# Dense blocks routed and their gate cells built inside the prompt steps; gathered rows moved behind them into the dense products

## The chip, the cores and the metric

One Trainium2 chip (trn2), one of its cores. The metric is device time in microseconds (us) of one execution of the whole kernel; the median of three runs before the change is 2382.33 us (2382.0 to 2384.28). All data are 32-bit floats.

## What is computed

One layer of a hybrid backbone: a mixer (long convolution beside retention), then a layer of product-key experts, on 128 prompt tokens and 512 latent tokens of width 1024. The change touches the expert layer alone. Cut to what matters:

```python
def _peer(h, w_q, sub_keys, u_tab, v_tab):                 # 8 heads, 16 experts each, 16384 experts
    q = (hf @ w_q).reshape(T, 8, 2, 128)
    s = jnp.einsum('thpd,hpkd->thpk', q, sub_keys)         # 128 + 128 half-key scores per head
    v1, i1 = lax.top_k(s[:, :, 0], 16)
    v2, i2 = lax.top_k(s[:, :, 1], 16)
    cand = (v1[..., :, None] + v2[..., None, :]).reshape(T, 8, 256)
    cidx = (i1[..., :, None] * 128 + i2[..., None, :]).reshape(T, 8, 256)
    top_s, pos = lax.top_k(cand, 16)
    idx = jnp.take_along_axis(cidx, pos, axis=-1)          # 128 experts per token
    gates = jax.nn.softmax(top_s, axis=-1)
    a = jax.nn.gelu(jnp.einsum('td,tkd->tk', x, u_tab[idx]))
    return jnp.einsum('tk,tkd->td', gates * a, v_tab[idx])
```

## The kernel before, in words

The 640 tokens are five blocks of 128 (tokens on the partitions): block 0 is the prompt, blocks 1 to 4 are latent. Three ways of applying the experts run side by side.

- **Prompt (block 0), gathered.** For each of its 128 expert columns one indirect DMA of POOL brings a row of `peer_u` for every token (128 x 1024 floats, 524,288 bytes) and another a row of `peer_v`. DVE takes the dot product with the token (`prompt_dots`, L1426), ACT turns the gated weight into a diagonal matrix (L914), and PE adds diagonal times row into a bank (`prompt_row`, L1872); every eight rows DVE adds the two banks to the sum (`prompt_sum`, L1437).
- **Latent blocks 1 and 2, gathered.** 256 row steps: the dot is again DVE's (L1499), and the weighted sum as well (L1516), 16 steps behind the dot. There are five slots for `u` rows and five for `v` rows.
- **Latent blocks 3 and 4, dense.** A matrix of gates over all 16384 experts is built from one-hot products: DVE makes two one-hot tiles per token (L1546, L1547), PE multiplies them (L1927), ACT copies four tokens' cells to a stage (L959), SP stores the stage to DRAM (`cells`). Then 64 pairs stream all of `peer_ut` and `peer_v` (two 1 MB tiles a pair, and 1 MB of cells every fourth pair) through PE: `before_gelu` (L1939) two pairs ahead, ACT's gelu (L970), DVE's product with the cells (L1560), and the product with `v` (L1953).

Routing turns scores into indices and gates: DVE finds the best eight, then the next eight of each half (L1330 to L1344), forms the 256 pairs (L1357), takes the best sixteen of them, and reads the keys out with one-hot products (`pick`, L1363 to L1367). I call the work on four (block, head) rows a *slice*; the latent blocks need eight of them.

The order is written out by hand. Each engine has one program, and semaphores join them.

1. *The prompt loop*, 18 steps (DVE L1446, PE L1884, ACT L906, POOL L672). A step is eight prompt rows: dots on DVE for step i, PE's rows for step i-1. Beside them PE makes one query product (eight calls of 128x512, L1892) and its scores (L1899) a step, and DVE routes one slice of all four latent blocks (one head) in two steps. POOL alternates a `u` gather of this step with a `v` gather of the step before, in order.
2. *The build*, 64 groups of four tokens (DVE L1541, PE L1922, ACT L953), each with one row step of the gathered blocks beside it.
3. *The dense pairs* (DVE L1552, PE L1945, ACT L966, SP L601), with the other 208 row steps spread evenly, 3.25 a pair.

## Time and profile before

| what | us |
|---|---|
| median of three runs | 2382.33 |
| the profiled execution | 2387.16 |
| its span | 2385.3 |
| PE busy in the span | 2032.9 (85%) |
| DVE busy | 1565.3 (66%) |
| POOL busy | 937.1 (39%) |
| ACT busy | 277.4 (12%) |
| moved by DMA | 657.24 MB, 276 GB/s over the span |

The profile is of one execution; times inside it count from the start of its span. The span lies 1.9 us under that execution's own time, and the execution 4.8 us over the median of the three runs. The page names for each engine its busy time, cuts the span into 40 slices, and follows back the chain of work that ended last.

### The profile page before, as it was taken

The page shows a single profiled execution, that of the slowest core. Times are in us where ns is not written, and L with a number is a line of the kernel's source. Part 1 is how long each engine was busy: PE and PEld are TensorE (multiplying, and loading weights), DVE is VectorE, ACT ScalarE, POOL GpSimd, SP SyncE. Part 2 cuts the span into 40 slices and gives each one's busy share as a digit, 9 for nine tenths or more (in the row PEclk, how much of TensorE's full clock was granted, in tenths as well). Part 3 has the DMA queues.
Part 4 walks back from the last instruction along what each step waited for, and adds up shares of the span by engine and source line. Part 5 has one row for each costly group of instructions (what it writes and reads, how often), then busy time and mean ns, then how long its engine had stood idle before and what let it go on. Part 6 is the DMA issues. An engine that isn't in the chain of part 4 may idle for free.

```text
span 2385.3 us, 19492 instructions
## 1 busy us (share of the span) xinstructions
PE 2032.9 (85%) x6566; PEld 1190.3 (50%) x6566; DVE 1565.3 (66%) x3418; ACT 277.4 (12%) x604; POOL 937.1 (39%) x811
## 2 busy tenths in 40 slices
PE   6999898668887998998565557999999999999996
PEld 2443654223643443443254445566666666666663
DVE  1485522674157999999899994646655555665545
ACT  2101221101112211111121110000000000000000
POOL 1000000000002767767356664545555555555531
PEclk9999998889898999999755558999999999999998
DMA  7145311002615999998688889999999999999983
GB/s 277 58 176 193 120 36 36 0 0 96 209 61 171 339 356 374 342 345 320 228 297 318 307 310 360 408 383 408 409 408 408 408 395 393 388 409 409 408 324 133
DMA packets 192754, 657.24 MB, mean 276 GB/s; under 512 B 16143, under 2 KB 32730, under 8 KB 183120
## 3 DMA queue, kind: packets, MB, share of 16 engines
q0 software_dynamic: 114672, 418.94, 46.9%
q1 hardware_dynamic: 77984, 237.06, 26.1%
q8 instruction: 53, 0.87, 0.1%
q14 instruction: 45, 0.37, 0.0%
HBM read 635.97 MB, written 19.97 MB: 275 GB/s over the span
## 4 chain that ended last, share of the span: by engine, by line
PE 37%; DVE 28%; DMA 9%; issue 2%; ACT 1%; SPq 0%; DVEq 0%; ACTq 0%; PEldq 0%
PE bank L1939 16%; PE bank L1953 15%; DMA W<-in_peer_ut 8%; PE bank L1588 4%; DVE RA L1426 4%; DVE RA L1499 3%; DVE HA L1547 3%; DVE TA L1516 2%; DVE W L1426 2%; DVE HA L1546 2%; DVE TA L1333 1%; DVE TA L1344 1%; DVE DA L1336 1%; PE bank L1844 1%; DVE TA L1341 1%
## 5 line engine op out<-in xcount | busy, mean ns | idle before, releaser
L701 POOL DMA_INDIRECT RA<-in_peer_u,RA x256 | 379.5, 1482 | 435.2 <-DVE sml L1499 380.5
L1939 PE MATMUL bank<-RA,W 128*128 128x256 f32 x2048 | 462.3, 385 | 37.6 <-DMA W<-in_peer_ut 37.5
L1939 PEld LDWEIGHTS bank<-RA,W 128*128 128x128 f32 x2048 | 394.0, 193 | 124.0 <-issue 36.6
L1953 PE MATMUL bank<-W,HA 128*128 128x512 f32 x1024 | 449.6, 592 | 0.0
L1516 DVE SCALAR_TENSOR_TENSOR TA<-RA,row_gates,TA 128x1024 f32<-128x1024 f32 x254 | 327.1, 1288 | 1.7
L1499 DVE CUSTOM_DVE_ANT_0 RA<-RA,HA 128x1024 f32<-128x1024 f32 x256 | 311.9, 1218 | 0.1
L1953 PEld LDWEIGHTS bank<-W,HA 128*128 128x128 f32 x1024 | 194.6, 190 | 218.5 <-issue 215.3
L701 POOL DMA_INDIRECT RA<-in_peer_v,RA x256 | 249.3, 974 | 118.9 <-issue 77.1
L1927 PE MATMUL bank<-HA 128*128 128x128 f32 x512 | 138.5, 452 | 116.8 <-DVE HA L1547 116.8
L1927 PEld LDWEIGHTS bank<-HA 128*128 128x128 f32 x512 | 119.7, 312 | 135.7 <-DVE HA L1547 126.9
L682 POOL DMA_INDIRECT RA<-in_peer_u,RA x86 | 103.4, 1202 | 206.6 <-DVE RA L1380 121.5
L1588 PE MATMUL bank<-W,HA 128*128 128x512 f32 x320 | 141.2, 602 | 5.3 <-ACT HA L747 5.3
L1892 PE MATMUL bank<-RA,W 128*128 128x512 f32 x240 | 124.8, 617 | 3.9 <-PE bank L1872 3.9
L659 POOL DMA_DIRECT2D TA<-in_hy_norm_g x1 | 0.6, 560 | 277.3 <-DVE HA L1267 277.3
L1560 DVE TENSOR_TENSOR HA<-DA 128x512 f32<-128x512 f32 x21 | 14.6, 694 | 140.4 <-PE bank L1953 116.3
L1588 PE MATMUL bank<-HA,W 128*128 128x128 f32 (+1 forms) x384 | 106.6, 436 | 0.0
L1426 DVE CUSTOM_DVE_ANT_0 RA<-RA,HA 128x1024 f32<-128x1024 f32 x86 | 102.1, 1223 | 2.5 <-DMA RA<-in_peer_u,RA 1.4
L1872 PE MATMUL bank<-DA 128*128 128x512 f32 x176 | 85.8, 618 | 20.7 <-ACT DA L914 10.2
L1588 PEld LDWEIGHTS bank<-W,HA 128*128 128x128 f32 x320 | 61.2, 193 | 82.9 <-issue 77.5
L1560 DVE TENSOR_TENSOR HA<-DA,TA 128x512 f32<-128x512 f32 x22 | 15.2, 693 | 132.1 <-PE bank L1953 132.1
L1588 PE MATMUL bank<-W,TA 128*128 128x512 f32 x160 | 80.3, 666 | 13.3 <-ACT TA L711 12.5
L1872 PE MATMUL bank<-W,DA 128*128 128x512 f32 x168 | 80.9, 610 | 12.0 <-DVEq L1441 5.6
(300 smaller groups left out, 2304.9 us busy)
## 6 DMA issues: line engine op xcount, KB each, us to landing
W<-in_peer_ut SPq DMA_DIRECT2D x64, 1024.0 KB, 12.3
W<-in_peer_v SPq DMA_DIRECT2D x64, 1024.0 KB, 9.0
W<-in_w_ada SPq DMA_DIRECT2D x12, 2048.0 KB, 9.3
W<-in_peer_wq SPq DMA_DIRECT2D x8, 2048.0 KB, 11.2
cells<-W SPq DMA_DIRECT2D x8, 2048.0 KB, 9.5
W<-in_w_in SPq DMA_DIRECT2D x7, 2048.0 KB, 13.0
W<-in_w_out SPq DMA_DIRECT2D x4, 2048.0 KB, 9.0
DA<-cells SPq DMA_DIRECT2D x8, 1024.0 KB, 20.4
```

The lines of the kernel that those rows point to most:

```text
L682: g.indirect_dma_start(out=pu[n % PSLOTS], out_offset=None, in_=io["peer_u"], in_offset=bass.IndirectOffsetOnAxis(ap=IDXP[:, n // TOPK, n ...
L701: g.indirect_dma_start(out=rows[n % RSLOTS], out_offset=None, in_=io["peer_u" if what == "dot" else "peer_v"], in_offset=bass.IndirectOffs ...
L1426: V.tensor_tensor_reduce(out=pu[n % PSLOTS], in0=pu[n % PSLOTS], in1=H2[:, 0, :], scale=1.0, scalar=0.0, op0=ALU.mult, op1=ALU.add, accum_ ...
L1499: V.tensor_tensor_reduce(out=urow[n % RSLOTS], in0=urow[n % RSLOTS], in1=H2[:, 1 + n // P, :], scale=1.0, scalar=0.0, op0=ALU.mult, op1=AL ...
L1516: V.scalar_tensor_tensor(acc, v, w, acc, ALU.mult, ALU.add).then_inc(s["vrow_used"], 1)
L1547: V.tensor_scalar(hot2[i], iota[:, :], keyT[1][:, t:t + 1], keyT[2][:, t:t + 1], ALU.is_equal, ALU.mult).then_inc(s["hot_ready"], 1)
L1588: ins = MM(out, l, r, start=(i == 0), stop=(i == len(pairs) - 1))
L1872: ins = MM(ps[:, :], diag[n % DSLOTS], pv[n % PSLOTS][:, j * 512:(j + 1) * 512], start=(k == 0), stop=(k == PSTEP - 1))
L1892: ins = MM(ps[:, :], w[:, k, c], h2T[:, k, 1:NB, :], start=(k == 0), stop=(k == KD - 1))
L1927: MM(bank[4 + g % 4][:, t % 4 * P:(t % 4 + 1) * P], hot2[t % 8], hot1[t % 8], start=True, stop=True).then_inc(s["cell_filled"], 1)
L1939: ins = MM(ps[:, a * ND * P:(a + 1) * ND * P], utile[p % 3][:, a, k, :], h2T[:, k, 1 + NG:NB, :], start=(k == 0), stop=(k == KD - 1))
L1953: ins = MM(bank[2 * b + j][:, :], act_w[p % 2][:, a, b * P:(b + 1) * P], vtile[p % 3][:, a, j * 512:(j + 1) * 512], start=(p == 0 and a == ...
```

## The change

Seventeen steps take the place of the loop and the build.

- Steps 0 to 7 make *two* query products and their scores a step, so that all scores stand by step 8. The scores of the gathered blocks are kept aside (in the area of X, which POOL first stores to DRAM as `x1` and SP reads back at pair 32).
- Steps 2 to 9 route the dense blocks alone: four slices (two heads of two blocks each), each over two steps.
- Steps 10 to 16 build the cells, nine groups a step (ten in the last), between the prompt's rows on PE, between its diagonals on ACT, and between its dots on DVE.
- Steps 12 to 16 also route the first two heads of the gathered blocks, a fifth of that slice at the end of each step. The other three such slices lie in pairs 1 to 15, a fifth a pair.
- All 272 row steps of the gathered blocks lie in the dense pairs: three a pair in the first sixteen, then 4.67.
- Banks of the loop are fixed (0 to 3 for prompt rows, 4 and 5 for queries, 6 and 7 for scores) and have their own semaphores. The prompt's last norm moves to pair 50.

The diff, cut to its core:

```diff
+STEPS = NKEYS // 8 + 1
+CELL_STEP = 10
+EXPERT_PAIR = (0, 6, 11, 16)
+PROMPT_PAIR = 50
...
+        def step_heads(s):
+            return range(2 * s, 2 * s + 2) if s < NQ // 2 else ()
+        def step_cells(s):
+            n = STEPS - CELL_STEP
+            i = s - CELL_STEP
+            return range(NPAIR * i // n, NPAIR * (i + 1) // n) if i >= 0 else ()
+        def step_slices(s):
+            j, half = (s - 2) // 2, s % 2
+            return [(j, k) for k in ((2, 3, 4) if half else (0, 1))] if 2 <= s < 10 else []
+        def pair_slices(p):
+            j, k = (p + 4) // 5, (p + 4) % 5
+            return [(j, k)] if 1 <= j < 4 else []
...
-        BUILD_ROWS = [(g, g + 1) for g in range(NPAIR)]
-        left = ROWS + TOPK - NPAIR
-        DENSE_ROWS = [(NPAIR + left * p // NPAIR, NPAIR + left * (p + 1) // NPAIR) for p in range(NPAIR)]
+        def row_share(p):
+            return 3 * min(p, 16) + (ROWS + TOPK - 48) * max(p - 16, 0) // (NPAIR - 16)
+        DENSE_ROWS = [(row_share(p), row_share(p + 1)) for p in range(NPAIR)]
...
+            for b in range(NB):
+                g.wait_ge(s["x1_ready"], b + 1)
+                g.dma_start(io["x1"][:, b * D:(b + 1) * D], X[:, b, :]).then_inc(s["x_spilled"], 16)
             g.wait_ge(s["prompt_topk"], 1)
...
+            queries_out(0)
+            for st in range(STEPS):
+                heads, cells = list(step_heads(st)), list(step_cells(st))
...
+                for k in range(PSTEP):
+                    if cells and k == PSTEP // 2:
+                        prompt_gelu(st)
+                    if st >= 1:
...
+                        A.activation(diag[n % DSLOTS], ident[:, :], ACT.Copy, scale=pwgt[:, n:n + 1]).then_inc(s["pdiag_ready"], 1)
+                    if heads and k % 4 == 1:
+                        scores_out(heads[k // 4])
+                    if heads and k % 4 == 3 and heads[k // 4] + 1 < NQ:
+                        queries_out(heads[k // 4] + 1)
+                    for g in cells[len(cells) * k // PSTEP:len(cells) * (k + 1) // PSTEP]:
+                        cells_out(g)
...
+            for st in range(STEPS):
+                slices, cells = step_slices(st), list(step_cells(st))
...
+                if st < NQ:
+                    prompt_dots(st, range(0, 3))
+                if st >= 2:
+                    prompt_sum(st - 2)
...
+                for j, k in slices[:1]:
+                    dense_slice(j, k)
+                for g in cells[:len(cells) // 2]:
+                    hot_group(g)
+                if st < NQ:
+                    prompt_dots(st, range(3, 6))
...
+                for j, k in slices[1:]:
+                    dense_slice(j, k)
+                if st < NQ:
+                    prompt_dots(st, range(6, 8))
...
+                for g in cells[len(cells) // 2:]:
+                    hot_group(g)
+                if st >= STEPS - 5:
+                    row_slice(route_p, 0, st - STEPS + 5)
...
+                for j, k in pair_slices(p):
+                    row_slice(route_g, j, k)
...
+            for st in range(STEPS):
+                heads, cells = list(step_heads(st)), list(step_cells(st))
...
+                for half, i in enumerate(heads):
...
+                        if k == 2:
+                            scores(i)
+                        if st >= 1 and k % 2:
+                            prompt_row((st - 1) * PSTEP + 4 * half + k // 2)
...
+                if not heads:
+                    for k in range(PSTEP):
+                        prompt_row((st - 1) * PSTEP + k)
+                        for g in cells[len(cells) * k // PSTEP:len(cells) * (k + 1) // PSTEP]:
+                            cell_group(g)
+            pe.wait_ge(s["psum_ready"], 2 * NQ)
```

How the order on the engines moves, at three places. In the rows `bank` is a bank of PSUM, `RA,W` are tokens and query weights, `DA`, `TA` or `W` beside `DA` a gathered `v` row and its diagonal, `HA` alone the one-hot tiles; a count stands behind x.

PE in the middle of the prompt loop, before: one call of a query product (L1892) stands ahead of each prompt row (L1872), eight rows to one query.

```order
L1892 MATMUL bank<-RA,W 128x512 x2
L1872 MATMUL bank<-W,DA 128x512 x2
L1892 MATMUL bank<-RA,W 128x512
L1899 MATMUL bank<-RA,TA 128x128 x4
L1872 MATMUL bank<-W,DA 128x512 x2
L1892 MATMUL bank<-RA,W 128x512
L1872 MATMUL bank<-DA 128x512 x2
```

The same place in steps 1 to 7 now:

```order
L2034 MATMUL bank<-RA,W 128x512 x2
L1984 MATMUL bank<-TA,DA 128x512 x2
L2034 MATMUL bank<-RA,W 128x512
L1994 MATMUL bank<-RA,TA 128x128 x4
L2034 MATMUL bank<-RA,W 128x512
L1984 MATMUL bank<-TA,DA 128x512 x2
L2034 MATMUL bank<-RA,W 128x512 x2
L1984 MATMUL bank<-W,DA 128x512 x2
```

Two calls of a query product (L2034) now stand ahead of each prompt row (L1984): four rows to one query, two queries a step.

PE behind the loop, before: the cells (L1927) come in one run of their own between the transposes of the keys and the dense products (L1939, L1953).

```order
L1916 MATMUL bank<-ident,mask 128x128
L1919 MATMUL bank<-ident,RA 128x128 x2
L1927 MATMUL bank<-HA 128x128 x256
L1939 MATMUL bank<-RA,W 128x256 x48
L1953 MATMUL bank<-W,HA 128x512 x8
```

And at the end of step 10 and the start of step 11 now:

```order
L1984 MATMUL bank<-W,DA 128x512 x2
L2004 MATMUL bank<-HA 128x128 x4
L1984 MATMUL bank<-DA 128x512 x2
L2004 MATMUL bank<-HA 128x128 x4
L1984 MATMUL bank<-DA 128x512 x2
L2004 MATMUL bank<-HA 128x128 x8
L1984 MATMUL bank<-TA,DA 128x512 x2
```

A group of four cells (L2004) follows each prompt row (L1984), and two groups follow each eighth row.

ACT at the end of the prompt loop, before: the diagonals of a step (L914) stand together, and the copies of the cells (L959) come after all of them.

```order
L914 ACTIVATE DA<-ident,TA 128x128 x5
L926 ACTIVATE TA<-TA 128x8
L914 ACTIVATE DA<-ident,TA 128x128 x8
L931 ACT_TABLE_LOAD
L931 ACTIVATE RA<-RA 128x512
L938 COPY RA<-bank 128x256 x2
L940 COPY RA<-bank 128x256
L959 COPY W<-bank 128x128x4 x9
```

And in the middle of step 10 now:

```order
L989 ACTIVATE DA<-ident,TA 128x128
L954 COPY W<-bank 128x128x4
L965 ACT_TABLE_LOAD
L965 ACTIVATE TA<-TA 128x8
L989 ACTIVATE DA<-ident,TA 128x128
L954 COPY W<-bank 128x128x4
```

Each diagonal (L989) now stands behind the copy (L954) of the cells that PE makes after the row before; the gelu of the prompt's dots (L965) stands in the middle of the step.

## Rows read from the trace of the kernel before

**Rows 1.** The page's 40 slices: what the DMA engines moved, GB/s.

```profile
GB/s 277 58 176 193 120 36 36 0 0 96 209 61 171 339 356 374 342 345 320 228 297 318 307 310 360 408 383 408 409 408 408 408 395 393 388 409 409 408 324 133
```

**Rows 2.** Windows: length; PE, PEld, DVE, ACT, POOL busy; PE clock; DMA share; GB/s.

```profile
833.80:884.20 50.40, 45.03 (x112) 20.19 (x111) 48.58 (x149) 7.89 (x22) 35.19 (x32) 0.97 0.96 365
1284.00:1326.00 42.00, 21.79 (x81) 18.84 (x81) 41.97 (x113) 5.97 (x11) 27.14 (x21) 0.50 0.86 302
1446.75:2364.00 917.25, 893.98 (x3072) 588.51 (x3072) 520.69 (x671) 42.09 (x77) 475.94 (x390) 0.99 0.98 385
1610.00:1850.00 240.00, 235.12 (x817) 154.40 (x816) 143.41 (x188) 10.80 (x20) 136.41 (x112) 1.00 1.03 408
```

**Rows 3.** Chain of waits: start, us, what; end of build, dense pairs.

```profile
1430.27 2.18 PE bank L1927 x8
...
1446.75 22.72 PE bank L1939 x96
1469.47 6.87 PE bank L1953 x16
1476.34 6.91 PE bank L1939 x32
...
2343.41 20.61 PE bank L1953 x48
```

**Rows 4.** Timeline of PE, prompt loop: start, us, instructions, idle before.

```profile
955.54 1.05 PE L1899 MATMUL bank<-RA,TA 128*128 128x128 f32 x8
956.43 1.88 PE L1872 MATMUL bank<-TA,DA 128*128 128x512 f32 x4
958.15 1.02 PE L1892 MATMUL bank<-RA,W 128*128 128x512 f32 x2
```

**Rows 5.** Timeline of DVE, steps 0 and 1 of the prompt loop.

```profile
780.08 1.23 DVE L1426 CUSTOM_DVE_ANT_0 RA<-RA,HA 128x1024 f32<-128x1024 f32 x1
...
783.52 1.65 DVE L1330 MAX8 TA<-DA 128x8 f32<-128x128 f32 x8
...
789.64 1.22 DVE L1426 CUSTOM_DVE_ANT_0 W<-W,HA 128x1024 f32<-128x1024 f32 x1
...
793.09 1.64 DVE L1341 MAX8 TA<-DA 128x8 f32<-128x128 f32 x8
...
796.98 1.23 DVE L1426 CUSTOM_DVE_ANT_0 RA<-RA,HA 128x1024 f32<-128x1024 f32 x1
```

**Rows 6.** Chain of waits: the same instructions of DVE two steps apart.

```profile
933.60 1.57 DVE TA L1330 x8
...
983.87 1.57 DVE TA L1330 x8
```

**Rows 7.** Timeline, DVE and PE, one group of the build.

```profile
1307.45 1.28 DVE L1516 SCALAR_TENSOR_TENSOR TA<-RA,row_gates,TA 128x1024 f32<-128x1024 f32 x1
...
1308.64 0.28 DVE L1546 TENSOR_SCALAR HA<-iota,RA 128x128 f32<-128x128 f32 x1
...
1309.23 2.17 PE L1927 MATMUL bank<-HA 128*128 128x128 f32 x8 [2.00 <-DVE HA L1547]
...
1310.47 1.21 DVE L1499 CUSTOM_DVE_ANT_0 RA<-RA,HA 128x1024 f32<-128x1024 f32 x1
```

**Rows 8.** Timeline of ACT and PE, prompt loop: copy, diagonal, row.

```profile
956.69 0.59 ACT L711 COPY DA<-bank 128x512 f32<-128x512 f32 x1 [5.74 <-PE bank L1899]
957.17 0.69 ACT L914 ACTIVATE DA<-ident,TA 128x128 f32<-128x128 f32 x2
...
1151.22 1.28 ACT L914 ACTIVATE DA<-ident,TA 128x128 f32<-128x128 f32 x4 [0.23 <-DVE TA L1467]
...
1151.67 6.22 PE L1872 MATMUL bank<-DA 128*128 128x512 f32 x8 [6.15 <-ACT DA L914]
```

**Rows 9.** Retention stage: one window (columns as in rows 2), PE's timeline.

```profile
250.00:260.00 10.00, 7.15 (x54) 6.39 (x55) 9.54 (x30) 0.00 (x0) 1.08 (x2) 1.00 0.69 257
...
250.45 1.16 PE L1680 MATMUL bank<-RA,TA 128*128 128x128 f32 x8 [0.52 <-DVE TA L1146]
```

More of the change, by code:

```diff
@@ new lines, in cells_out, with expert_exp @@
+            def cells_out(g):
+                c = g // (TCHUNK // 4)
+                act.wait_ge(s["cell_filled"], 4 * (g + 1))
+                if c >= 2 and g % (TCHUNK // 4) == 0:
+                    act.wait_ge(stage_stored[c % 2], 16 * (c // 2))
+                t = g % (TCHUNK // 4) * 4
+                A.copy(stage[c % 2][:, :, t:t + 4], bank[4 + g % 4][:, :].rearrange("p (t i) -> p i t", t=4)).then_inc(
+                    s["stage_filled"], 1)
+            def expert_exp(gates, n):
+                act.wait_ge(s["pair_ready"], n)
+                A.activation(gates, gates, ACT.Exp).then_inc(s["exp_done"], 1)
@@ L923, in _, with prompt_gelu @@
+            def prompt_gelu(i):
                 if i < NQ:
@@ new lines, in pairs, with all_pairs @@
+            def pairs(R):
+                pp = R["pairp"].rearrange("p (q k) -> p q k", q=4)
+                return ([cand[:, q, :, :].rearrange("p i j -> p (i j)") for q in range(4)],
+                        [R["pairv"][:, q, :] for q in range(4)], [pp[:, q, :] for q in range(4)])
+            def all_pairs(R):
+                V.tensor_copy(R["topif"], R["topi"])
+                link(V.tensor_tensor(cand, R["topv"][:, :, 0, :].unsqueeze(3).to_broadcast([P, 4, 16, 16]),
+                                     R["topv"][:, :, 1, :].unsqueeze(2).to_broadcast([P, 4, 16, 16]), ALU.add))
@@ new lines, in route, with normalize @@
+            def route(R, S, k, sel):
+                if k == 0:
+                    best_eight(*halves(R, S))
+                elif k == 1:
+                    next_eight(*halves(R, S))
+                elif k == 2:
+                    all_pairs(R)
+                    best_eight(*pairs(R))
+                elif k == 3:
+                    next_eight(*pairs(R))
+                    first_keys(R, sel)
+            def normalize(R, gates, n):
+                rows = gates.shape[1] * gates.shape[2]
+                gs, gr = R["gsum"][:, 0:rows], R["grec"][:, 0:rows]
+                link(V.tensor_reduce(gs.rearrange("p (b h) -> p b h", b=gates.shape[1]), gates, AX.X, ALU.add))
+                link(V.reciprocal(gr, gs))
+                V.tensor_tensor(gates, gates, gr.rearrange("p (b h) -> p b h", b=gates.shape[1]).unsqueeze(3).to_broadcast(
+                    list(gates.shape)), ALU.mult).then_inc(s["gates_ready"], 1)
+                dve.wait_ge(s["gates_ready"], n)
@@ L1873, in prompt_row @@
                              start=(k == 0), stop=(k == PSTEP - 1))
-                    if k == PSTEP - 1 and j == 0:
-                        done(ins, t)
                 ins.then_inc(s["pv_used"], 1)
-                if k == PSTEP - 1:
-                    pe.wait_ge(s["pv_used"], n + 1)
-                    pe.sem_inc(bank_filled[t_pv(i, 1) % 8], 1)
-            w = weight(pe, W_Q)
-            product(free_bank(pe, t_q(0))[:, :], t_q(0), [(w[:, k, 0:P], h2T[:, k, 1:NB, :]) for k in range(KD)])
@@ new lines, in scores, with cell_group @@
+            def scores(i):
+                pe.wait_ge(s["q_read"], i + 1)
+                if i >= 2:
+                    pe.wait_ge(s["s_read"], i - 1)
+                for j in range(NL):
+                    ins = MM(bank[6 + i % 2][:, j * P:(j + 1) * P], qTl[i % 2][:, j * P:(j + 1) * P],
+                             keysT[i // 8][:, i % 8, :], start=True, stop=True)
+                ins.then_inc(s["s_filled"], 1)
+            def cell_group(g):
+                if g >= 4:
+                    pe.wait_ge(s["stage_filled"], g - 3)
+                for t in range(4 * g, 4 * g + 4):
+                    pe.wait_ge(s["hot_ready"], t + 1)
+                    MM(bank[4 + g % 4][:, t % 4 * P:(t % 4 + 1) * P], hot2[t % 8], hot1[t % 8], start=True, stop=True).then_inc(
+                        s["cell_filled"], 1)
@@ L1920, in _ @@
[L1920 to L1928 removed]
+            w = weight(pe, W_Q)
```

475 lines of the change are left out of this document (227 added, 248 removed).

## Prediction

> **What bounds the kernel now.** I read the page's 40 slices first, then windows of each stage, then the chain of waits, then the timelines of DVE, PE and ACT where the chain runs through them. The slices show 408 to 409 GB/s again and again late in the span and never more [rows 1]: that is the most that the DMA engines deliver here. In the prompt loop DVE is busy 48.6 of 50.4 us [rows 2], and its pattern comes back after 50.3 us [rows 6], so a step is 25.15 us, DVE's. In the build DVE is busy 41.97 of 42 us, and PE, at a granted clock of 0.50, waits for it [rows 2]. In the dense pairs PE is busy 894 of 917 us, yet it does not bind alone. A pair is 6.91 + 6.87 = 13.78 us of PE [rows 3], and moves 3.25 x 2 rows of 0.524 MB, two tiles (2.10 MB) and a quarter of a load of cells (0.26 MB): 5.77 MB, which in 13.78 us would be 418 GB/s. The window at full load shows 408 [rows 2]. From the end of the first dense product (1476.3) to that of the last (2364.0) a pair took 887.7 / 63 = 14.09 us [rows 3], which is what 5.77 MB take at 409. **So the dense pairs already stand at the DMA limit, and this change puts 64 more row steps into them.** In exchange it takes the build away. The forecast is the balance of the two, against the profiled execution (span 2385.3 us).
>
> **Steps 0 to 9: 25 us later than before.** A prompt row takes PE 1.72 us (956.43 to 958.15), so one instruction of 128x512 takes 0.43; a query product has sixteen of them, 6.88, and its scores 0.89 [rows 4]. Before, a step had 8 x 1.72 + 6.88 + 0.89 = 21.5 us of PE, under DVE's 25.15. Steps 1 to 7 now have two queries: 13.76 + 2 x 7.77 = 29.3 us, over DVE's. DVE's work on one slice, split over two steps, is what it was: six dots and both best-eight passes give 10.0 us of routing in the even step (6.1 and 3.9, rows 783.52 to 789.64 and 793.09 to 796.98) [rows 5]. The two steps together hold 50.3 us [rows 6], of which 16 dots at 1.15 are 18.4 and the sums and weights 3.9, so 18.0 are left for the odd step. That makes DVE 21.0 us in even steps and 28.9 in odd ones. DVE's sum in step i waits for all of PE's step i-1, so PE's steps follow one another without a gap and set the pace. PE's first row starts near 782, just behind the end of DVE's step 0 (780.1) [rows 5]. Its two leading query calls lie ahead of that (1.7), and step 7 lacks one query (6.9): PE's step 7 ends at 782 - 1.7 + 7 x 29.3 - 6.9 = 978.5, and step 6 at 956. DVE still has 25.4 us of step 7 to do behind the latter (981.5), then 21.0 and 28.9: step 10 begins at 1031.4. At the old pace it would have begun at 780.1 + 9 x 25.15 = 1006.5. Storing X ahead of the gathers is costed at nothing, as POOL has no other work there; bare, its 2.62 MB are 6.4 us at 408, the upper end.
>
> **Steps 10 to 16: the cells end at 1285.** Step 10 first waits for ACT's exponential and the dense gates' softmax; no row shows this alone, so from nothing to 6 us, and I take 2.7. With three dots and a sum (4.75) the first one-hot starts at 1038.9. From here the chain is ring-shaped. PE's row (1.72) is followed by a group of cells (0.89, taken from the scores, which are the same eight 128x128 instructions, and some 0.1 until the last lands) [rows 4]; ACT copies the group, and can start the next instruction 0.48 later (956.69 to 957.17); that is the next row's diagonal, and PE starts 0.45 behind it (1151.22 to 1151.67) [rows 8]. A link is 1.72 + 1.0 + 0.96 = 3.7 us, eight links and the ninth group (0.89 + 0.48) are 31.0 us a step. DVE's own work is less: 9.2 of dots, 1.75 of sums and weights, nine groups of one-hots at 1.83 (1308.64 to 1310.47) [rows 7], 27.4 in all. It waits for slots, as only eight one-hot tiles exist. The slice of the gathered blocks comes behind the step's last one-hot, and PE's next group needs DVE, so its parts are added whole: 6.1, 3.9 and 13.9 in steps 12 to 15. During them PE idles, and starts slow: behind a gap of 6.15 us eight instructions took 6.22 us and not 3.44 [rows 8]; I take 2.2 for each of four times. Six steps are 186.0; less step 16's missing dots 3.45, plus 23.9, plus three slow starts 6.6, gives 1252 for step 16's first one-hot. That step has ten groups, no dots and its first row done ahead: 8 x 3.7 + 2.7 - 1.7 + 2.2 = 32.8. **Cells end at 1285; before they ended at 1432.5 [rows 3]: 147 us gained.** Bounds of this part: DVE's own work alone, 1243; half clock throughout, under the rivals.
>
> **The dense pairs: 1102 us in place of 931.5.** Before, the first product ended 43.8 us after the last cell [rows 3]. Tile 0 is now loaded before the last store of cells, and the first gates ahead of tile 2: I take 36, between 30 and 44. Pairs 1 to 5 carry dots only: 14.0 each as before, 70. In pairs 6 to 15 everything is level: PE 13.8; DVE 0.7 for the product, 5.6 for a fifth of a slice (28.0), three rows at 1.15 + 1.19 [rows 5, 7], 0.3 for softmax, 13.6; DMA 3 x 1.049 + 2.36 = 5.5 MB, 13.5 at 408. Three chains of equal length hit each other's waits, so 14.5 each (13.8 to 15.5): 145. From pair 16 on a pair carries 4.67 rows: 4.67 x 1.049 + 2.36 = 7.25 MB, at 408 GB/s [rows 2] 17.8 us; DVE needs 11.6 of it and PE 13.8. For 44.6 pairs that is 794. Reading X and the last scales back (4.2 MB) adds 10. The last 3.4 pairs load no tiles and only `v` rows, so PE's 13.8 counts: 47. Sum 36 + 70 + 145 + 794 + 10 + 47 = 1102, **170 us lost**. The end behind the last product stays 21.3 us (2364.0 to 2385.3) [rows 3].
>
> The Trainium skill, "DMA: Bandwidth & Descriptors", section "Where 436 GB/s comes from", puts the ceiling of one core's loads at about 435 GB/s. By it the 44.6 pairs would take 16.7 us each, and the sum would come out some 49 us lower. The flat 408 in [rows 1] speaks against it, and I go by the row.
>
> **Sum.** 1285 + 1102 + 21.3 = 2408 against 2385.3: 23 us more. The profiled execution stands 4.8 us over the median of the runs shown; put on that median, 2382.3 + 23 = **2405 us**.
>
> **Rivals.** *The ring does not bind (faster).* If a link of row, cells, copy and diagonal takes not 3.7 us but less than 3.4, DVE's eighth of a step (27.4 / 8), the cell steps run at DVE's work: 6 x 3.6 less, step 16 about 14 less, no slow starts (6.6), 42 us in all: 2363. For it: DVE is the only engine that is never idle in both stages now [rows 2]. Against: ACT's order is fixed, the copy stands ahead of the diagonal.
>
> *Half clock in the cell steps (much slower).* At half clock a row is 3.44 and a group 2.17 [rows 7], a link 6.6, a step 55 us: 24 more seven times, 2573. For it: the build ran at 0.50 throughout [rows 2]. Against: in the retention stage bursts of 1.16 us with gaps of 0.5 to 0.6 held 1.00 with PE busy 7.15 of 10 us [rows 9], and here PE would be busy about 23 of 31. [...]
>
> *Gathers lower the rate (slower).* If more rows in the mix bring the pairs from 408 to the dense stage's mean of 385 [rows 2], a pair is 18.8 us: 47 more, 2452. *A higher rate (faster)*: 16.7 us a pair, 2356.
>
> **How the numbers follow.** Forecast 0.60, ring not binding 0.16, half clock 0.08, lower rate 0.12, higher rate 0.04. About 0.2% (4.8 us) is what a measurement of this kernel tells from no change; the unknown ends of the forecast (the start of the pairs, pairs 6 to 15, the slow starts: 25 us either way) put 0.08 of its 0.60 within that. Faster 0.16 + 0.04 = 0.20, same 0.08, slower 0.52 + 0.12 + 0.08 = 0.72. The range reaches to 2352 below and 2452 above; half clock and the far tails, 0.17, stay outside.
>
> **What would show it.** Right: PE busy without a gap in steps 1 to 7, about 29 us a step; cell steps of 31 us, and some 6 more where a slice ends them, with PE waiting for ACT's diagonal; the last cell near 1285; from pair 16 on 17.8 us a pair at 408 GB/s, PE waiting on tiles or on DVE. Wrong: a last cell before 1250 or after 1330, a clock near 0.5 in steps 10 to 16, or pairs under 17 or over 18.5 us.

## The result, and the profile of the changed kernel

The changed kernel takes 2412.52 us (median of four runs, 2410.78 to 2413.97) where the kernel before took 2382.56 beside it (2382.0 to 2384.28): a ratio of 1.0124, 95% interval 1.0108 to 1.0139, 30 us slower. The forecast was 2405, slower by 23. The profiled execution took 2413.97 us, its span 2411.5; that is 1.5 us over the median, where the profiled execution before stood 4.8 over its own, so the two spans lie 26.2 us apart and the two medians 30.

First the page's slices, to be held against [rows 1]: the clock granted to TensorE, in tenths, and GB/s.

```profile
PEclk9999998888998999889898999999999898999997
GB/s 270 59 178 190 119 35 35 0 0 135 210 50 193 342 315 282 325 265 345 252 229 255 277 376 350 390 408 409 407 408 409 409 410 407 408 407 408 406 411 201
```

From slice 27 to 39 the rate lies flat at 406 to 411 GB/s, while slices 14 to 24 (784 to 1447 us) hold 229 to 376: DMA has room in the steps and the first pairs, and none in most of the pairs.

Next, windows by stage (columns as in [rows 2]): steps 1 to 7; steps 8 and 9; cell steps; from the last cell to the first product; pairs to 15; pairs at full load; the end.

```profile
781.00:985.00 204.00, 196.72 (x540) 93.67 (x540) 155.50 (x461) 37.79 (x108) 126.21 (x113) 1.00 0.87 309
985.00:1036.00 51.00, 34.03 (x64) 13.75 (x64) 48.61 (x149) 7.34 (x20) 36.35 (x34) 0.80 0.89 329
1036.00:1297.00 261.00, 186.41 (x742) 113.51 (x742) 211.74 (x739) 57.30 (x131) 99.27 (x95) 0.92 0.71 254
1297.00:1341.00 44.00, 34.09 (x117) 25.43 (x116) 17.09 (x63) 5.20 (x7) 12.30 (x11) 0.84 0.95 364
1341.00:1560.00 219.00, 206.91 (x714) 136.40 (x714) 183.29 (x445) 17.85 (x27) 104.26 (x85) 0.98 0.93 350
1560.00:2340.00 780.00, 658.25 (x2140) 420.89 (x2139) 526.90 (x659) 28.58 (x58) 434.58 (x400) 0.93 1.03 408
2340.00:2412.00 72.00, 39.72 (x107) 20.82 (x105) 54.48 (x61) 3.27 (x6) 22.58 (x18) 0.78 0.63 232
```

Read them for the limit of each stage. In steps 1 to 7 PE is busy 197 of 204 us and DVE only 156: PE binds, as forecast. In the cell steps no engine is full: DVE is busy 212 of 261, PE 186. That points to a ring, in which each engine waits for another. At full load PE is busy 658 of 780 us and DVE 527, and DMA's share is over 1: the bytes bind.

The ring itself, on PE in the second half of step 10 (start, us, instructions, idle before and what ended it):

```profile
1063.39 1.05 PE L2004 MATMUL bank<-HA 128*128 128x128 f32 x8
1065.42 1.99 PE L1984 MATMUL bank<-W,DA 128*128 128x512 f32 x4 [0.97 <-ACT DA L989]
1067.24 1.05 PE L2004 MATMUL bank<-HA 128*128 128x128 f32 x8
1069.27 1.99 PE L1984 MATMUL bank<-DA 128*128 128x512 f32 x4 [0.97 <-ACT DA L989]
```

and the same on ACT:

```profile
1064.48 0.58 ACT L954 COPY W<-bank 128x512 f32<-128x512 f32 x1 [4.55 <-PE bank L2004]
1064.96 0.40 ACT L989 ACTIVATE DA<-ident,TA 128x128 f32<-128x128 f32 x1
```

From 1065.42 to 1069.27 is one link: 3.85 us, of which PE waits 0.97 for ACT's diagonal; ACT makes it right behind the copy of the group (1064.48), and copies the group only when its last product has landed.

The start of the pairs, on PE:

```profile
1295.18 1.95 PE L2004 MATMUL bank<-HA 128*128 128x128 f32 x16
1299.07 7.17 PE L2061 MATMUL bank<-RA,W 128*128 128x256 f32 x32 [1.94 <-DVE TA L1526]
1311.15 9.45 PE L2061 MATMUL bank<-RA,W 128*128 128x256 f32 x32 [4.90 <-DMA W<-in_peer_ut]
1323.67 10.01 PE L2061 MATMUL bank<-RA,W 128*128 128x256 f32 x32 [3.07 <-DMA W<-in_peer_ut]
1333.52 7.03 PE L2075 MATMUL bank<-W,HA 128*128 128x512 f32 x16
```

The last cells are multiplied by 1297.1, and the first product with `v` ends at 1340.5, 43.4 us later. The second and third products with `u` wait for their tiles and run slowly (9.45 and 10.01 us for what takes 6.91 in [rows 3]): the clock granted from 1309 to 1316 and from 1322.5 to 1329.5 us is 0.51, the 1.2 GHz level.

Last, the page's costliest groups of the pairs (busy, mean ns, idle before and what ended it), and a piece of the chain of waits at full load (start, us, what):

```profile
L2075 PE MATMUL bank<-W,HA 128*128 128x512 f32 x1024 | 481.1, 626 | 84.7 <-DVE HA L1659 84.7
L2061 PE MATMUL bank<-RA,W 128*128 128x256 f32 x2048 | 471.8, 390 | 67.9 <-DMA W<-in_peer_ut 66.0
L1630 DVE SCALAR_TENSOR_TENSOR TA<-RA,row_gates,TA 128x1024 f32<-128x1024 f32 x254 | 326.5, 1286 | 136.4 <-DMA RA<-in_peer_v,RA 126.3
L1613 DVE CUSTOM_DVE_ANT_0 RA<-RA,HA 128x1024 f32<-128x1024 f32 x256 | 312.6, 1224 | 128.4 <-DMA RA<-in_peer_u,RA 127.2
```

```profile
1984.98 18.09 DMA RA<-in_peer_u,RA
...
2004.59 22.68 DMA RA<-in_peer_u,RA
...
2039.93 13.55 DMA RA<-in_peer_v,RA
```

DVE waits 254 us for gathered rows (126.3 and 127.2), and PE waits 85 for DVE's product with the cells, which stands behind those rows in DVE's order. PE's 66 us of waits for tiles of `peer_ut` are another matter; the experiments come to them.

| stretch | forecast | measured |
|---|---|---|
| step 10 begins | 1031.4 | 1035.2 |
| cells end | 1285 | 1297.1 |
| last cell to end of first product | 36 | 43.4 |
| from there through pairs 1 to 15 | 215 | 207.8, to DVE's 17th product with the cells |
| pairs 16 to 60 | 804 | 801.9, from there to the 61st |
| to the end of the last product | 47 | 38.2 (2388.5) |
| behind the last product | 21.3 | 23.0 |

Against the kernel before: cells end 135.4 us earlier (1432.5), the pairs take 1091.4 us in place of 931.5, 159.9 more, and the tail 1.7 more. That makes 26.2, the difference of the two spans.

### The profile page after: what moved, and what is told of

Same layout as the page of the kernel before. It is cut to its first block, busy times and chain, and to the rows that moved or that the text cites. A ratio compares the mean times of both kernels' runs of the same rounds, so it can differ in the third digit from the quotient of the medians.

```text
span 2411.5 us, 19470 instructions
## 1 busy us (share of the span) xinstructions
PE 2014.1 (84%) x6566; PEld 1153.6 (48%) x6566; DVE 1590.2 (66%) x3426; ACT 285.5 (12%) x633; POOL 878.5 (36%) x816
## 4 chain that ended last, share of the span: by engine, by line
DMA 29%; PE 28%; DVE 8%; POOL 5%; issue 4%; ACT 3%; DVEq 0%; SPq 0%; ACTq 0%
DMA RA<-in_peer_v,RA 16%; DMA RA<-in_peer_u,RA 10%; PE bank L1984 8%; POOL RA L727 5%; PE bank L1700 4%; PE bank L2034 4%; PE bank L2061 4%; PE bank L2075 3%; DMA W<-in_peer_ut 3%; PE bank L2004 2%; PE bank L1956 1%; DVE TA L1630 1%; ACT W L954 1%; DVE RA L1515 1%; ACT DA L989 1%
## 5 line engine op out<-in xcount | busy, mean ns | idle before, releaser
L2075 PE MATMUL bank<-W,HA 128*128 128x512 f32 x1024 | 481.1, 626 | 84.7 <-DVE HA L1659 84.7
L2061 PE MATMUL bank<-RA,W 128*128 128x256 f32 x2048 | 471.8, 390 | 67.9 <-DMA W<-in_peer_ut 66.0
L727 POOL DMA_INDIRECT RA<-in_peer_u,RA x256 | 301.3, 1177 | 331.5 <-DVE sml L1613 264.8
L1630 DVE SCALAR_TENSOR_TENSOR TA<-RA,row_gates,TA 128x1024 f32<-128x1024 f32 x254 | 326.5, 1286 | 136.4 <-DMA RA<-in_peer_v,RA 126.3
L1613 DVE CUSTOM_DVE_ANT_0 RA<-RA,HA 128x1024 f32<-128x1024 f32 x256 | 312.6, 1224 | 128.4 <-DMA RA<-in_peer_u,RA 127.2
L2075 PEld LDWEIGHTS bank<-W,HA 128*128 128x128 f32 x1024 | 204.1, 201 | 328.3 <-issue 233.7
L727 POOL DMA_INDIRECT RA<-in_peer_v,RA x256 | 272.4, 1064 | 204.8 <-DVE TA L1630 146.4
L1700 PE MATMUL bank<-W,HA 128*128 128x512 f32 x320 | 141.6, 603 | 5.2 <-ACT HA L773 5.2
L708 POOL DMA_INDIRECT RA<-in_peer_u,RA x86 | 95.5, 1111 | 64.8 <-DVE TA L1515 39.7
L2034 PE MATMUL bank<-RA,W 128*128 128x512 f32 x240 | 114.0, 592 | 0.0
L1984 PE MATMUL bank<-W,DA 128*128 128x512 f32 x168 | 86.8, 644 | 25.9 <-ACT DA L989 24.3
L1984 PE MATMUL bank<-DA 128*128 128x512 f32 x176 | 89.8, 637 | 20.8 <-ACT DA L989 19.8
L1984 PE MATMUL bank<-TA,DA 128*128 128x512 f32 x168 | 85.2, 634 | 24.2 <-ACT DA L989 24.1
L1700 PEld LDWEIGHTS bank<-W,HA 128*128 128x128 f32 x320 | 61.3, 193 | 83.1 <-issue 77.8
L1562 DVE TENSOR_SCALAR HA<-iota,TA 128x128 f32<-128x128 f32 x256 | 72.4, 283 | 37.6 <-PE bank L2004 37.6
L2004 PEld LDWEIGHTS bank<-HA 128*128 128x128 f32 x512 | 71.4, 205 | 47.4 <-issue 46.4
L1700 PE MATMUL bank<-W,TA 128*128 128x512 f32 x160 | 80.3, 666 | 13.3 <-ACT TA L737 12.5
L1563 DVE TENSOR_SCALAR HA<-iota,TA 128x128 f32<-128x128 f32 x256 | 88.6, 346 | 0.0
```

The costliest lines, as they stand in the source:

```text
L708: g.indirect_dma_start(out=pu[n % PSLOTS], out_offset=None, in_=io["peer_u"], in_offset=bass.IndirectOffsetOnAxis(ap=IDXP[:, n // TOPK, n ...
L727: g.indirect_dma_start(out=rows[n % RSLOTS], out_offset=None, in_=io["peer_u" if what == "dot" else "peer_v"], in_offset=bass.IndirectOffs ...
L1563: V.tensor_scalar(hot2[i], iota[:, :], keyT[1][:, t:t + 1], keyT[2][:, t:t + 1], ALU.is_equal, ALU.mult).then_inc(s["hot_ready"], 1)
L1613: V.tensor_tensor_reduce(out=urow[n % RSLOTS], in0=urow[n % RSLOTS], in1=H2[:, 1 + b, :], scale=1.0, scalar=0.0, op0=ALU.mult, op1=ALU.add ...
L1630: V.scalar_tensor_tensor(acc, v, w, acc, ALU.mult, ALU.add).then_inc(s["vrow_used"], 1)
L1700: ins = MM(out, l, r, start=(i == 0), stop=(i == len(pairs) - 1))
```

## The experiments

Each ratio is to the kernel before, run beside it. The changed kernel's is 1.0124 (1.0108 to 1.0139), and gains against it are the difference of the two ratios times 2382.6 us. Two tables serve all of them. Steps are measured from the start of one gelu of ACT (L965, one a step) to the next, in the trace of each run:

| from step to step | changed | diagonals ahead | slice in steps 2 to 6 | half queries | first three edits |
|---|---|---|---|---|---|
| 0 to 7, sum | 204.0 | 204.0 | 210.7 | 182.0 | 210.8 |
| 10 to 11 | 33.4 | 29.3 | 31.8 | 31.8 | 27.2 |
| 11 to 12 | 31.8 | 28.0 | 31.8 | 31.8 | 27.7 |
| 12 to 13 | 39.9 | 33.3 | 31.8 | 39.9 | 28.7 |
| 13 to 14 | 37.6 | 32.3 | 31.8 | 37.6 | 29.1 |
| 14 to 15 | 40.4 | 34.6 | 31.8 | 40.5 | 27.2 |
| ACT's last copy of cells starts | 1297.2 | 1254.4 | 1272.2 | 1271.7 | 1239.3 |

Pairs are measured from one product of DVE with the cells (L1659, one a pair) to the next, mean us:

| kernel | first 16 | 16 to 60 | last 3 |
|---|---|---|---|
| before | 13.9 | 14.30 | 13.8 |
| before, early tiles | 13.3 | 14.23 | 9.5 |
| changed | 14.2 | 18.22 | 9.8 |
| changed, early tiles | 13.2 | 18.22 | 9.8 |
| 192 row steps | 14.1 | 15.17 | 13.8 |
| 192 row steps, early tiles | 13.3 | 14.62 | 8.6 |
| half rows of `v` | 13.4 | 16.01 | 13.8 |
| all five edits | 16.8 | 16.69 | 8.7 |

DVE makes this product up to two pairs ahead of PE's product with `v`, and it loses this lead where it waits for rows. So the columns show DVE's pace; where PE's differs, the text says so.

### Diagonals one row ahead

```diff
-                    if st >= 1:
-                        n = (st - 1) * PSTEP + k
+                        ks = (k,) if not cells else (0, 1) if k == 0 else (k + 1,) if k + 1 < PSTEP else ()
+                        for n in [(st - 1) * PSTEP + kk for kk in ks]:
...
```

> In the cell steps ACT makes each diagonal one row ahead, so that it stands before the copy of the row's group and no longer behind the copy of the one before; nothing is left out. Theory (the ring of row, cells, copy and diagonal binds, and what is late next is DVE): PE's wait of 0.97 us for ACT before each row goes; a step without a slice falls from 31.8 us (step 11 of the changed kernel) to DVE's 27.4 of work and the 2.8 it waits for ACT's gelu, some 30 us; steps 10 to 16 get 10 to 20 us shorter, and the whole kernel as much: 2393 to 2403 us. Rival A (the ring was all, DVE does not wait elsewhere): the 42 us of the prediction's rival, about 2371. Rival B (the DMA limit of the pairs, or DVE alone, sets the end): within 4 us of 2412.

Measured: 2367.24 us, ratio 0.9933 (0.9912 to 0.9954): 45 us gained. The theory on record for this run expected 10 to 20; its rival A, 42, was right, and it is the price that the prediction had put on a ring that does not bind. PE in a step without a slice now:

```profile
1075.46 1.88 PE L1985 MATMUL bank<-W,DA 128*128 128x512 f32 x4
1077.18 1.05 PE L2005 MATMUL bank<-HA 128*128 128x128 f32 x8
1078.07 1.88 PE L1985 MATMUL bank<-W,DA 128*128 128x512 f32 x4
```

A link is 2.61 us (1075.46 to 1078.07), with no wait for ACT. A window of the cell steps shows who binds now:

```profile
1036.00:1254.00 218.00, 178.27 (x740) 110.49 (x741) 208.49 (x738) 56.91 (x129) 108.41 (x94) 0.90 0.83 304
```

DVE is busy 208 of 218 us. The expectation's mistake was to leave DVE 2.8 us of waiting for gelu in a step. In the changed kernel that wait is 2.82 us in step 10, where ACT loads gelu's table again behind the exponential (1.28 us), and 1.4 to 1.8 us in steps 11 to 15; with the diagonals ahead it is 0.28 in each of them. It was a part of the ring. A step without a slice is now 28.0 us, near DVE's own 27.4, and a slice at its end costs 4.3 to 6.6 us more, about its own work. PE still starts slow behind a slice (rows of 2.5 to 3.6 us), but DVE sets the pace, so this is not added.

### The first slice in steps 2, 4 and 6

```diff
+ROW_PARTS = {2: (0,), 4: (1, 2), 6: (3, 4)}
...
+                for k in ROW_PARTS.get(st, ()):
+                    row_slice(route_g, 0, k)
...
-                if st >= STEPS - 5:
-                    row_slice(route_p, 0, st - STEPS + 5)
```

> The first slice of the gathered blocks moves from the ends of steps 12 to 16 into steps 2, 4 and 6, where PE binds and DVE is idle for about 7 of 29 us a step; nothing is left out. Theory (a slice at the end of a step is added whole, with a slow start of PE behind it): the cells end 24 us of slice and up to 9 us of slow starts earlier, steps 2 to 6 get at most 5 us longer, and all later work moves up as it is: 2380 to 2390 us. Rival A (the pairs are bound by bytes that cannot start earlier, and give it back): over 2405. Rival B (the slice ran in DVE's idle time of the cell steps anyway): within 4 us of 2412.

Measured: 2381.97 us, ratio 0.9990 (0.9977 to 1.0002): 32 us gained, as the theory had it. The table shows where: the cell steps come back to 31.8 us each, so a slice at a step's end had cost 8.1, 5.8 and 8.7 us; steps 0 to 7 got 6.8 longer, a little over the 5 expected; cells end 25 us earlier. Of the other 7 us, 6 lie between ACT's last copy of cells and DVE's first product with them (17.9 us in this trace, 24.1 in the changed kernel's); what shortened this stretch was not tested.

### The first slice in pairs 0 to 4

```diff
-EXPERT_PAIR = (0, 6, 11, 16)
+EXPERT_PAIR = (5, 10, 15, 20)
...
-            return 3 * min(p, 16) + (ROWS + TOPK - 48) * max(p - 16, 0) // (NPAIR - 16)
+            return 3 * min(max(p - 4, 0), 16) + (ROWS + TOPK - 48) * max(p - 20, 0) // (NPAIR - 20)
```

(`pair_slices` gives slice p // 5, part p % 5, and the steps hold none.)

> The first slice of the gathered blocks leaves the steps and lies in pairs 0 to 4, the other three in pairs 5 to 19; the row steps begin in pair 4, three a pair for sixteen pairs, then 5.45; nothing is left out. Theory (cells lose 24 us of slices and up to 9 of slow starts; in the pairs the same bytes wait for a later start, pairs 0 to 4 move 2.36 MB each and leave DMA idle for 5 x 6 us and more): what the cells gain is given back by the bytes, 2400 to 2420 us. Rival A (pairs not bound by bytes): 2380. Rival B (the gathered rows crowded into fewer pairs become DVE's or the rate falls): over 2425.

Measured: 2409.58 us, ratio 1.0107 (1.0094 to 1.0120), not to be told from the changed kernel. Cells end 32 us earlier, and from the first to the last product with the cells the pairs take 1086 us and not 1058: 28 given back. The windows show how: right behind the cells the DMA engines now have less to do, 289 GB/s, where they move 343 in the same 155 us behind the changed kernel's cells.

```profile
1265.00:1420.00 155.00, 149.74 (x535) 103.09 (x535) 93.11 (x319) 13.61 (x20) 32.99 (x30) 0.98 0.77 289
...
1560.00:2330.00 770.00, 623.68 (x2010) 395.81 (x2009) 535.74 (x673) 30.24 (x60) 458.75 (x407) 0.91 1.03 407
```

So where bytes bind, it matters little whether the slice stands in front of the pairs or in them. It was worth something in steps 2 to 6, where PE hardly waits for DVE (busy 197 of 204 us).

### Tiles of peer_ut one pair earlier

```diff
+            load_utile(3)
             for p in range(NPAIR):
-                if p + 3 < NPAIR:
-                    load_utile(p + 3)
+                if p + 4 < NPAIR:
+                    load_utile(p + 4)
```

> SP issues the tile of peer_ut for pair p+4 ahead of the tile of peer_v for pair p+3, and so one product of PE earlier; nothing is left out. Theory (the first twelve pairs took 18.9 us each because each tile of peer_ut is asked for only one pair, 13.8 us, before PE needs it, and lands 14 to 22 us later): the waits of PE for these tiles, 66 us in all, mostly go before pair 16; the pairs behind are bound by bytes at 408 GB/s, so the end moves by what DMA left idle ahead of them, at most 35 us (14.5 MB): 2380 to 2395 us. Rival (DMA is the limit in those pairs as well, the late tiles are its queue): within 5 us of 2412, and the waits move to other tiles or rows.

Measured: 2396.22 us, ratio 1.0051 (1.0038 to 1.0064): 17 us gained. The page's groups of the two products:

```profile
L2076 PE MATMUL bank<-W,HA 128*128 128x512 f32 x1024 | 503.7, 650 | 120.6 <-DVE HA L1660 120.6
L2062 PE MATMUL bank<-RA,W 128*128 128x256 f32 x2048 | 457.3, 382 | 8.4 <-DMA W<-in_peer_ut 6.4
```

The wait for tiles fell from 66.0 us to 6.4, and 36 of it came back as a wait for DVE's product, which stands behind the row steps in DVE's order. The second table agrees: pairs 16 to 60 stay at 18.22 us, and the gain is 16 times 1.0 us in the first sixteen, where bytes did not yet bind. The expectation's figure of 18.9 us a pair there was a misreading of the chain of waits, which sets down a transfer from its issue to its landing, also while PE still works: the pairs took 14.2.

### The same in the kernel before

The same lines of SP's program are changed in the kernel before.

> The kernel before, with the tile of peer_ut for pair p+4 asked for ahead of the tile of peer_v for pair p+3; nothing is left out. Theory of the prediction (the dense pairs of before stood at the DMA limit: 5.77 MB a pair at 409 GB/s are 14.09 us): no change, within 4 us of 2382. Rival (they stood at PE's 13.78 us, with a late tile behind each load of cells, as every fourth pair of 14 to 22 us in that trace has it, and the rate of 408 was the result): up to 63 x 0.31 = 20 us less, 2362 to 2375 us.

Measured: 2361.01 us, ratio 0.9898 (0.9881 to 0.9915): 24 us faster than the kernel before, with the same bytes. This goes against the prediction's first part; the rival on record had put it at up to 20. The groups of the product with `u`, before and in this run:

```profile
L1939 PE MATMUL bank<-RA,W 128*128 128x256 f32 x2048 | 462.3, 385 | 37.6 <-DMA W<-in_peer_ut 37.5
L1940 PE MATMUL bank<-RA,W 128*128 128x256 f32 x2048 | 454.4, 380 | 13.9 <-DMA W<-in_peer_ut 13.9
```

Some 14 us of either wait lie ahead of the first product. Within the pairs PE was idle for 23.2 us before, all of it for tiles, and is idle for 5.6 in this run, all of it for DVE. The slices of this run, for [rows 1]:

```profile
GB/s 284 58 175 195 121 37 36 0 0 85 214 72 137 332 365 367 339 339 331 230 293 316 323 322 335 403 407 407 409 408 408 409 408 408 409 408 408 408 386 149
```

and its windows in the pairs:

```profile
1500.00:1600.00 100.00, 100.00 (x352) 66.58 (x351) 60.20 (x79) 4.50 (x9) 55.24 (x46) 1.00 1.03 408
1600.00:1850.00 250.00, 250.00 (x876) 165.98 (x875) 151.56 (x192) 11.06 (x21) 126.30 (x114) 1.00 1.03 408
```

Here the rate is flat at 407 to 409; in [rows 1] it fell to 383 to 395 in four slices of the same stage and to 324 near the end. In the trace of before mostly three pairs of 13.8 us are followed by one of 14 to 22, and each fourth pair is the one beside which SP issues a load of cells. So before this edit the pairs did not stand at the DMA limit all the time; 14.09 us a pair was a mean of PE's 13.8 and of late tiles, and its agreement with 5.77 MB at 409 GB/s was chance in part. From the end of PE's first product with `v` to that of the last, this run takes 864.3 us where it was 887.7. The two limits are close: in the 350 us of the windows above PE is busy throughout and the rate is 408 as well, and from pair 30 to 59 (PE's products with `v` end at 1886.7 and 2296.6) a pair takes 14.13 us, which is 5.77 MB at 408 GB/s. The second table's 14.23 and 9.5 us a pair come from DVE's lead over PE: in this run it is lost in pairs 16 to 60, where DVE waits for rows, and in the kernel before only at the end.

### 192 row steps, then with early tiles; half rows of v

The first leaves out the last 64 row steps. The second is the same with the early tiles. The third gathers 512 numbers of `v` in place of 1024 for each row behind the fifth. (Its index picks half of another row, which changes the values and not the bytes.)

```diff
-ROWS = NG * P
+ROWS = 192
```

> The last 64 of the 256 row steps of the gathered blocks are left out (the experts of their last two heads; all four slices are still routed), so that the pairs carry about the 208 row steps that they carried before the change. Theory (bytes at 408 GB/s set the pairs): 64 steps of 1.049 MB are 67 MB, 164 us at 408, until a pair comes down to PE's 13.8 us; 48 pairs of 3.33 rows move 5.85 MB each, 14.3 us: the end moves by 140 to 165 us, to 2247 to 2272 us, about the dense stage of before. Rival A (the pairs are set by PE's 13.8 us and its waits, rows hidden): less than 60 us gained. Rival B (DVE's rows, 64 x 2.34 us, are it): 150 us as well, which the run with half-width rows of v tells apart.

Measured: 2292.65 us, ratio 0.9617 (0.9588 to 0.9647): 121 us gained, less than the 140 to 165 expected. PE still waited 64.2 us for tiles of `peer_ut`, and a window of the pairs shows less than 408 GB/s:

```profile
1800.00:2000.00 200.00, 176.66 (x612) 117.50 (x611) 110.89 (x146) 8.41 (x16) 101.70 (x84) 0.95 0.98 390
```

> The last 64 row steps of the gathered blocks are left out as in the run with 192 row steps, and the tiles of peer_ut are asked for one pair earlier. Theory (the 120 us that the 64 steps cost, and not 164, were cut short by the late tiles: pairs 16 to 60 took 15.17 us on average, three of 13.8 and one of up to 23): they fall to 14.3 us, what 5.85 MB take at 408 GB/s, or a little less, and the first twelve gain some 12 us: 2240 to 2260 us. Rival (with this mix DMA gives only the 380 to 396 GB/s that the windows of that run show): within 15 us of 2292.

Measured: 2238.5 us, ratio 0.9379 (0.9360 to 0.9398). The same stretch:

```profile
1800.00:2000.00 200.00, 189.10 (x652) 124.34 (x651) 114.43 (x143) 8.56 (x17) 88.80 (x85) 0.97 1.02 409
```

The rival (a lower rate with this mix) falls: with the tiles in time the rate is 408 again. And now the price of the 64 steps can be read clean, between the two kernels with early tiles: (1.0051 - 0.9379) x 2382.6 = 160 us, where 67 MB at 408 GB/s are 164. So the main term of the prediction is shown, and the 121 us were cut short by late tiles.

```diff
+                wide = n < RSLOTS or what == "dot"
+                g.indirect_dma_start(out=rows[n % RSLOTS] if wide else rows[n % RSLOTS][:, 0:D // 2], ...
```

> Each gathered row of v behind the fifth brings its first 512 numbers only (2 KB packets in place of 4 KB, 0.262 MB in place of 0.524); the number of gathers, DVE's sums and all waits stay as they are, so the sums are made with half of each row old. Theory (bytes): 251 x 0.262 = 66 MB less, 14.8 us a pair from pair 16 on at 408 GB/s: 120 to 160 us gained, 2250 to 2290 us. Rival A (DVE's row work or the issue of gathers on POOL sets the pairs): less than 30 us gained. Rival B (the smaller packets move at a lower rate): 30 to 110 us gained, with fewer than 390 GB/s in the slices of the pairs.

Measured: 2313.52 us, ratio 0.9701 (0.9686 to 0.9716): 101 us gained. DVE's row work and the number of gathers were unchanged, so rival A falls: these are bytes, not work. The theory's 120 to 160 missed here too. The rate in the windows at full load, 373 to 388, is what rival B named, but the run with 192 whole rows showed 389 to 396 there, and it was the tiles; in this run PE waits 85.9 us for them. Whether smaller packets cost anything by themselves stays open; half rows with early tiles were not tried.

### Tiles of pair 1 ahead of the last chunk of cells

```diff
                     load_utile(0)
+                    sp.wait_ge(stage_stored[0], 16 * (NCHUNK // 2))
+                    load_utile(1)
+                    load_vtile(1)
                     sp.wait_ge(s["pv_used"], P)
                     load_vtile(0)
-            sp.wait_ge(stage_stored[0], 16 * (NCHUNK // 2))
-            load_utile(1)
-            load_vtile(1)
```

> SP loads the tiles of pair 1 ahead of the last chunk of cells and no longer behind its store; nothing is left out. Theory (the first product came 43 us after the last cell, not 36, because the tiles of pairs 1 and 2 and two loads of cells share the DMA engines right behind the last store): the tile of pair 2, for which PE's third product with u waits, lands 5 to 10 us earlier, and the end moves as much: 2402 to 2408 us. Rival (bytes later give it back, or the store itself is slowed by the loads beside it): within 4 us of 2412.

Measured: 2408.3 us, ratio 1.0100 (1.0085 to 1.0114); its interval still touches the changed kernel's. In the trace the first product of DVE with the cells follows the last copy of cells by 18.7 us, not 24.1. PE's waits for tiles of `peer_ut` add up to 73.0 us there, 7 more than before the edit. The direction is the theory's; the end is too near to the noise to be told.

### Half of each query product

```diff
-                            ins = MM(bank[4 + q % 2][:, :], w[:, k, q % 4 * P:(q % 4 + 1) * P], h2T[:, k, 1:NB, :],
+                            if k in (0, 1, 6, 7):
+                                ins = MM(bank[4 + q % 2][:, :], w[:, k, q % 4 * P:(q % 4 + 1) * P], h2T[:, k, 1:NB, :],
...
```

> Four of the eight calls of each query product in steps 0 to 7 are left out (the contraction over half of the width, so the latent blocks' routing is that of other scores). Theory (PE sets steps 1 to 7): a step holds 8 calls of 0.43 us less, 29.2 - 3.4 = 25.8 us, which is still above DVE's mean of 24.95; steps 1 to 7 end 23 us earlier, the rest moves up as it is: 2386 to 2392 us. Rival A (DVE's odd steps of 28.9 us set the pace together with PE's even ones): 10 to 15 us. Rival B (gathers or DVE set it): within 4 us of 2412.

Measured: 2388.81 us, ratio 1.0017 (1.0002 to 1.0032): 25 us gained, 22 of them in steps 0 to 7. The sum is the theory's; the shape is nearer to rival A's. The steps do not come to 25.8 us each: from step 2 to 7 they took 28.9, 23.0, 28.9, 22.3 and 28.9. DVE's long step of 28.9, which the prediction had worked out, is what binds next in every second one. The cell steps below stayed as they were (the table), so what a stage gains above the pairs reaches the end.

### Three edits, and five

The diagonals ahead, the slice in steps 2 to 6 and the early tiles:

> The diagonals one row ahead, the first slice in steps 2, 4 and 6, and the tiles of peer_ut asked for one pair earlier, together; nothing is left out. The three runs alone gained 45, 30.5 and 16 us against the changed kernel. Theory (they act in different places; only the slices overlap, since with the diagonals ahead they added 5.3, 4.3 and 6.6 us where they had added 8.1, 5.8 and 8.7): 45 + 20 to 25 + 16 = 81 to 86 us, 2326 to 2332 us. Rival A (the limit of 408 GB/s takes part of it back, since the pairs' bytes are the same): over 2345. Rival B (with ring and slices gone DVE waits in the cell steps for nothing, and more comes): under 2320.

Measured: 2332.41 us, ratio 0.9794 (0.9778 to 0.9809): 79 us gained, a little under the 81 to 86 of the theory. The cell steps are at 27.2 to 29.1 us, DVE's own work, and from 1500 to 2260 us the rate is 408. Rival A took little; rival B did not come.

To these the early tiles of pair 1 and an even spread of the row steps:

```diff
-            return 3 * min(p, 16) + (ROWS + TOPK - 48) * max(p - 16, 0) // (NPAIR - 16)
+            return 6 * min(p, 4) + (ROWS + TOPK - 24) * max(p - 4, 0) // (NPAIR - 4)
```

> Diagonals a row ahead, first slice in steps 2, 4 and 6, tiles of peer_ut a pair earlier, tiles of pair 1 ahead of the last chunk of cells, and the row steps spread as six a pair in the first four pairs and 4.4 a pair behind; nothing is left out. Theory (only bytes are left in the pairs; with the first three edits DMA was below 400 GB/s in two stretches of the dense stage only, 45 us at 364 and 70 us at 329, worth 5 + 14 us at 408): 10 to 18 us less than their 2332, 2314 to 2322 us. Rival (DVE, with 5.6 us of a slice and 4.4 row steps of 2.34 in pairs 6 to 15, or the start of the pairs takes it back): within 5 us of 2332.

Measured: 2323.23 us, ratio 0.9741 (0.9725 to 0.9757), 2.6% faster than the kernel before, and 13 us by ratio under the three edits, within the 10 to 18 of the theory. Which of the two edits gave them was not tested. The windows of its pairs:

```profile
1265.00:1560.00 295.00, 265.01 (x879) 171.09 (x880) 266.17 (x588) 19.18 (x32) 183.25 (x148) 0.95 1.02 400
1560.00:2260.00 700.00, 607.56 (x2000) 388.22 (x1999) 458.10 (x576) 26.96 (x54) 372.12 (x343) 0.93 1.03 408
```

Where the changed kernel's first pairs moved 350 GB/s, these move 400; the pairs are 16.8 us from the first on, and 16.7 behind. So bytes bind almost from the start of the pairs.

## Why the prediction came out as it did

1. **What bounds before.** The ceiling of 408 to 409 GB/s was read rightly: no slice of the pairs in any of these traces is over 413. That the dense pairs of before "already stand at the DMA limit" was wrong: early tiles took 24 us off the same bytes, and only with them do the pairs from 30 on take the 14.13 us of the limit. The mistake was to let an average of 14.09 us agree with a quotient, without looking at single pairs. It did little harm to the sum, because the new pairs from pair 16 on, with 7.25 MB, do stand at the limit.
2. **Steps 0 to 9.** Right but for 3.8 us, which are there by the end of step 7. Steps 1 to 7 were forecast at 29.3 us and took 29.1 on average, bound by PE; the next two, 21.0 and 28.9, took 20.9 and 28.9. Half queries show that PE was what bound.
3. **Cell steps.** The ring was the mechanism: putting each diagonal ahead of ACT's copy gave 45 us, where the rival had been priced at 42. The link was mis-sized, 3.7 for 3.85, some 8 us over the seven steps. That a slice at a step's end is added whole, with a slow start, holds: 8.1 and 5.8 us for parts that were forecast at 6.1 + 2.2 and 3.9 + 2.2. With the 3.8 us from above, cells end 12 us late.
4. **Half clock in the cell steps** did not come as a whole: the granted clock was 0.92 on average. From 1064 to 1148 us, with PE waiting 0.97 us ahead of each row, it was 1.00, the 2.4 GHz level, and a row took 1.98. Behind waits of 2.5 to 5.2 us it fell to the 1.2 GHz level for some microseconds, and the next row took 3.57 to 3.78; the prediction had put such a slow start behind the slices. The Trainium skill, "TensorE: Matmul & The Clock Gate", section "HAM oscillation", shows matmuls that fall back to half clock behind each wait, in a kernel whose waits are longer than the bursts between them. The long waits here agree with that; the ring's, 0.97 us beside 2.9 of work, are not of that kind.
5. **The start of the pairs** was the step that failed most for its size: 43.4 us in place of 36. The gates and tile 0 were ahead, as forecast, but the third product with `u`, which stands before the first with `v` on PE, waited 3.07 us for a tile that SP could issue only behind the last store, and the second had waited 4.90; both ran slowly behind it, at the 1.2 GHz level in part.
6. **Pairs.** 18.22 us from pair 16 on against 18.03 with the reading back of X; the price of the 64 added row steps is 160 us by experiment, 164 by the rate. The last pairs took 38 us and not 47: PE makes its products with `u` two pairs ahead, so behind 2350 us one of them was left beside four with `v`, where the forecast charged one for each pair; [rows 3] show the same end before, three products with `v` in a row. At full load PE waits for DVE, and DVE for rows, more than PE waits for tiles.
7. **Another rate** did not come, neither lower with more gathers nor higher: from 1560 to 2340 us the pairs moved 408 GB/s. The Trainium skill, "DMA: Bandwidth & Descriptors", section "Where 436 GB/s comes from", gives 435 GB/s as the ceiling of a core's DMA ports and about 358 as the limit of HBM for one core; no run here stands at either.

The sum, 2408 for the span, came within 3.5 us of 2411.5, and part of that is luck: cells 12 us late, pairs 11 us short. The kernel is slower because the build that was saved (135 us) cost less than the bytes that came back in the pairs (160 us). With tiles early in both kernels the change costs 36 us (ratios 1.0051 and 0.9898), so the late tiles did not cause it.

## What to carry to other kernels

Count the bytes of the stage into which work is moved before you count the engine time that the move saves: work that was hidden beside a build bound by DVE is not hidden beside products bound by DMA. Where no engine is full in a stage, look for a ring of short waits, and ask whether one member can go a step ahead; here one line of ACT's order was worth 45 us, more than the whole change lost. A mean that agrees with a limit is no proof of it: look at single repeats, since three of 13.8 us and one of 15 have the mean that a limit at 14.1 would have, and take the late transfers away to see which it was.
